# First norm's scale from a broadcast load, early products on zeros, first queries head by head, and gate products inside attention

### What is the reference?

```python
def first_block(x, ...):
    for i in range(DEPTH):                      # DEPTH = 2
        h = rmsnorm(x, norm_mix[i])
        x = x + (sliding_window_attention(h, ...) if i % 2 == 0 else short_gated_conv(h, ...))
        h = rmsnorm(x, norm_ffn[i])
        x = x + peer_ffn(h, peer_w_query[i], peer_sub_keys[i], peer_u[i], peer_v[i])

def peer_ffn(xn, w_query, sub_keys, expert_u, expert_v):
    q = (xt @ w_query).reshape(T, PEER_HEADS, 2, QUERY_HALF)
    s = jnp.einsum('thpd,hpnd->thpn', q, sub_keys)
    s_top, i_top = lax.top_k(s, PEER_TOPK)      # per half
    cand = s_top[:, :, 0, :, None] + s_top[:, :, 1, None, :]
    g_s, sel = lax.top_k(cand, PEER_TOPK)       # 16 of 256, gives idx
    g = jax.nn.softmax(g_s, axis=-1)
    a = jnp.einsum('td,thkd->thk', xc, jnp.take(expert_u, ic, axis=0))
    w = gc * jax.nn.gelu(a, approximate=False)
    return jnp.einsum('thk,thkd->td', w, jnp.take(expert_v, ic, axis=0))

# third layer's mixer
merged = (jax.nn.sigmoid(gate_a) * (y_a @ w_branch_a) + jax.nn.sigmoid(gate_b) * (y_b @ w_branch_b))
x = x + merged @ w_out
```

### What does the change do?

Four things are altered. The first layer's norm scale is loaded, already repeated on 128 partitions (512 KB), into ring slot 0, and the two norms of that layer's mixer use it in place of TensorE's products; the weights in the ring move up by one slot, and the small tensor of all scales is loaded later. TensorE starts with four products on a zeroed part of that slot. The first block of queries in steps 0, 1 and 5 is made head by head (q0a, q0b), with keys and top-k by head. In the third layer the gate products go between attention's chunks, and the late block's query and its three top-k stages are put at other places of step 5's dense part. Beside these, a norm signals each half of its columns, so that transposes of the first half can begin; the square-root function is used once on ScalarE ahead of the first feed-forward norm; and the waits on the identity load move.

```diff
@@ -117,14 +117,27 @@
       "y": 2.1, "x": 1.3, "dot": 1.32, "angles": 2.5, "load": 1.28, "hop": 0.06}
 
 
+BY_HEADS = (0, 1, 5)
+
+
 def parts_of(name):
 
-    return 1 if name[:2] in ("uq", "uk", "uv") else 4
+    return 1 if name[:2] in ("uq", "uk", "uv") else 2 if asks(name) and len(name) > 2 else 4
+
+
+def asks(name):
+
+    return name[0] == "q" and name[1:2].isdigit()
 
 
 def halved_top(s, b):
 
-    return ["0a", "0b"] if (s, b) == (0, 0) else [str(b)]
+    return ["0a", "0b"] if b == 0 and s in BY_HEADS else [str(b)]
...
     def taken(name, *before, table=None, **kw):
         return put("ACT", "take", name, US["take"], product(name, *before, **kw), table=table)
 
-    def attention(part, *before):
+    def attention(part, *before, gates):
...
             if c + 2 < n:
                 score[c + 2] = put("PE", "score", f"{part}_s{c + 2}", US["score"], *before)
+            for j in range(4 * c // n, 4 * (c + 1) // n):
+                gate = put("PE", "mm", gates, US["quarter"], part=j)
             av = put("PE", "av", f"{part}_s{c}", US["av"], turned(f"{part}_p{c}", probs))
+        put("ACT", "take", gates, US["take"], gate, table="sigmoid")
         return put("DVE", "end", part, US["end"] - 0.7, av, probs)
 
...
@@ -257,24 +273,39 @@
     def picked(step, b):
         put("PE", "key", f"key{b}", US["key"], (step, "take", f"q{b}", 0), step=step)
 
-    def best(step, b):
-        names = halved_top(step, b)
-        for name in names:
-            top = (step, "key", f"key{b}", 0)
-            for kind in ("topA", "topB", "topC"):
+    def best(step, b, kinds=("topA", "topB", "topC")):
+        for name in halved_top(step, b):
+            top = (step, "key", f"key{name}", 0)
+            if kinds[0] != "topA":
+                before = {"topB": "topA", "topC": "topB"}[kinds[0]]
+                top = (step, before, name, len(US[before]) - 1)
+            for kind in kinds:
                 for j, us in enumerate(US[kind]):
                     exp = [(step, "gate_exp", name, 0)] if (kind, j) == ("topC", 3) else []
-                    us = us / 2 + 0.1 if len(names) > 1 else us
+                    us = us / 2 + 0.1 if len(halved_top(step, b)) > 1 else us
                     top = put("DVE", kind, name, us, top, *exp, part=j, step=step)
                     if (kind, j) == ("topB", 2):
-                        put("ACT", "gate_exp", name, US["gate"] / len(names), top, table="exp", step=step)
+                        put("ACT", "gate_exp", name, US["gate"] / len(halved_top(step, b)), top, table="exp", step=step)
+
+    def asked_by_heads():
+
+        for name in ("q0a", "q0b"):
+            for j in range(2):
+                made = put("PE", "mm", name, US["quarter_T"], (s, "copy", "ffn1", 0), part=j)
+                if (name, j) == ("q0b", 0):
+                    put("PE", "key", "key0a", US["key"] / 2 + 0.1, taken)
+            taken = put("ACT", "take", name, US["take"] - 0.2, made)
+        put("PE", "key", "key0b", US["key"] / 2 + 0.1, taken)
 
     def late(n):
...
         for b in LATE[layer(s)][n:n + 1] * tile(s):
             put("ACT", "take", f"q{b}", US["take"], asked(s - 1, b), step=s - 1)
             picked(s - 1, b)
-            best(s - 1, b)
+
+    def late_best(n, *kinds):
+        for b in LATE[layer(s)][n:n + 1] * tile(s):
+            best(s - 1, b, kinds or ("topA", "topB", "topC"))
 
     first = normed("mix", (s - 2, "X", "", 0) if s >= TILES else ("x", s))
...
         x = out_products(f)
     else:
         for n in ("q", "k", "v", "lat"):
             kept = taken(n, first, us=US["lat_part"] if n == "lat" else None)
         put("DVE", "sq", "lat", US["lat"], kept)
         rope = put("DVE", "rope", "moba", US["rope2"], kept)
-        late(0)
+        gate = product("ga0", first)
         turned("moba_q", rope)
         moba = turned("moba_k", rope)
-        attention("moba", moba)
+        put("ACT", "take", "ga0", US["take"], gate, table="sigmoid")
+        attention("moba", moba, gates="ga1")
         norm = put("DVE", "norm", "lat", US["lat"], put("ACT", "root", "lat", 0.6, (s, "sq", "lat", 0), table="sqrt"))
         lat = turned("lat", norm)
         for n in ("uq0", "uq1", "uk", "uv"):
             up = taken(n, lat, us=US["small"] * (1 + (n == "uq0")))
         rope = put("DVE", "rope", "mla", US["rope3"], up)
-        for n in ("ga0", "ga1"):
-            taken(n, first, table="sigmoid")
+        late(0)
+        late_best(0, "topA")
         for n in ("mla_q0", "mla_q1", "mla_k0", "mla_k1"):
             mla = turned(n, rope)
-        for n in ("gb0", "gb1"):
-            taken(n, first, table="sigmoid")
-        end = attention("mla", mla)
+        taken("gb0", first, table="sigmoid")
+        end = attention("mla", mla, gates="gb1")
+        late_best(0, "topB")
         turns = [put("PE", "turn", n, US["turn"], end) for n in ("o0", "o1")]
         put("ACT", "copy", "o0", US["take"], turns[0])
...
@@ -316,6 +349,8 @@
             both = products([(s, f"{e}0"), (s, f"{e}1")], o, us=US["branch"])
             for n in range(2):
                 merged = put("DVE", "branch", f"{e}{n}", US["branches"] * (1 + (e == "brb")), both[n])
+            if e == "bra":
+                late_best(0, "topC")
         turned("mrg0", merged)
         x = out_products(turned("mrg1", merged))
...
         put("PE", "gain", "final", US["gain"], last)
 
     for i, b in enumerate(queries(s)):
-        if s == 0 and i > 0:
+        if i == 0 and s in BY_HEADS:
+            asked_by_heads()
+            continue
+        if s == 0 and i > 1:
             picked(s, b - 1)
         made = asked(s, b)
...
-            names.insert(4, names.pop(names.index("ups")))
+            names.insert(6, names.pop(names.index("ups")))
         for name in names:
             if name[0] != "q" or len(name) != 2:
...
                 block(s, f"q{b}")
                 out.append(("keys", s - 1, str(b), 0))
             if (s, name) == (0, f"qkv{QKV[0]}"):
-                out.extend([("x", 1, "", 0), ("const", 0, "", 0)])
+                out.extend([("x", 1, "", 0), ("gain", 0, "", 0), ("const", 0, "", 0)])
         for b in queries(s):
             if b not in LATE[layer(s)]:
...
@@ -497,7 +539,8 @@
 
 def slot_first(n):
 
-    return {0: [(1, "mm", "qkv0", 3)], 2: [(1, "mm", "qkv2", 3)], 4: [(1, "mm", "qkv1", 3)]}.get(n, [])
+    return {0: [(1, "norm", "mix", 0)], 1: [(1, "mm", "qkv0", 3)], 3: [(1, "mm", "qkv2", 3)],
+            5: [(1, "mm", "qkv1", 3)]}.get(n, [])
 
 
...
@@ -909,6 +952,9 @@
         o_of = {"win0": big[:, 0:BLK], "win1": big[:, BLK:2 * BLK], "moba0": big[:, 0:BLK], "mla0": big[:, BLK:2 * BLK]}
         latT = qT[:, 4:7, :]
 
+        mix_gain = ring[:, 0, 0:D]
+        zeros = ring[:, 0, D:D + BLK]
+
         y = [ps("y0"), ps("y1")]
         acc = [ps("acc0"), ps("acc1")]
...
         gain_in = sem("gain_in")
+        mix_gain_in = sem("mix_gain_in")
+        zeros_ready = sem("zeros_ready")
         lat_gain_in = sem("lat_gain_in")
         row_in = [sem(f"row_in{i}") for i in range(RING)]
...
@@ -985,7 +1033,7 @@
         for key in ORDER["PE"]:
             if key[1] == "turn":
                 tp_order.append((key[0], key[2]))
-            elif key[1] == "gain" and (key[0], key[2]) != (1, "mix"):
+            elif key[1] == "gain":
                 tp_order += [(key[0], key[2], 0), (key[0], key[2], 1)]
...
@@ -1006,8 +1054,6 @@
             return tp[tp_index[s, name] % 2]
 
         def gain_bank(s, which, half):
-            if (s, which) == (1, "mix"):
-                return y[half]
             return tp[tp_index[STEPS - 1 if which == "final" else s, which, half] % 2]
...
@@ -1032,6 +1078,8 @@
                 elif what == "gain":
                     sp.dma_start(gain[0:8 * (2 * LAYERS + 1), :], gains.rearrange("a (c n) -> (a c) n", n=P))\
                         .then_inc(gain_in, 16)
+                elif what == "mix_gain":
+                    sp.dma_start(mix_gain, gains[0:1, :].broadcast_to([P, D])).then_inc(mix_gain_in, 16)
                 elif what == "ident":
                     sp.dma_start(id_s[:], ident).then_inc(ident_in, 16)
...
@@ -1079,10 +1127,12 @@
                 if n >= RING:
                     slot_done(pool, n - RING)
                 elif n == 0:
+                    pool.wait_ge(h_ready.sem, h_ready.count(1, "mix"))
+                elif n == 1:
                     pool.wait_ge(acc_done.sem, acc_done.count(1, ("qkv0", 3)))
-                elif n == 2:
+                elif n == 3:
                     pool.wait_ge(acc_done.sem, acc_done.count(1, ("qkv2", 3)))
-                elif n == 4:
+                elif n == 5:
                     pool.wait_ge(acc_done.sem, acc_done.count(1, ("qkv1", 3)))
                 nc.gpsimd.indirect_dma_start(
...
 
             def gain_rows(s, which):
-                if (s, which) == (0, "mix"):
-                    pe.wait_ge(ident_in, 16)
+                if (s, which) == (0, "ffn"):
```

(116 more changed lines are left out.)

11 lines of the change are left out of this document (2 added, 9 removed).

### What did one profiled run look like?

How to read it: one execution, slowest core, us unless ns; L and a number is a source line. 1 busy time by engine, 2 the same in 40 slices (tenths; PEclk the granted TensorE clock), 3 DMA queues, 4 the chain that set the end, 5 groups by cost and what they waited for, 6 DMA issues and landing times.

```text
span 2327.3 us, 21061 instructions
## 1 busy us (share of the span) xinstructions
PE 1854.6 (80%) x6238; PEld 949.4 (41%) x6238; DVE 1665.8 (72%) x3580; ACT 934.2 (40%) x2670; POOL 897.8 (39%) x772
## 2 busy tenths in 40 slices
PE   8978878877888777888877777887877788888876
PEld 5534344522654246445423333532433336422222
DVE  3388777778857776778877766787777767786445
ACT  3244673335323331344343552344255623444333
POOL 0143445324523443434335433244344333344342
PEclk8999989988999979999999989898998899999999
DMA  7199999999999999999999999999999999999998
GB/s 304 66 421 420 421 408 422 421 417 412 413 420 419 420 402 421 421 419 420 417 418 408 417 417 421 417 421 396 421 421 414 414 422 420 373 421 421 421 422 332
DMA packets 133656, 937.02 MB, mean 403 GB/s; under 512 B 15726, under 2 KB 16294, under 8 KB 21158
## 3 DMA queue, kind: packets, MB, share of 16 engines
q0 software_dynamic: 110592, 805.36, 83.7%
q1 hardware_dynamic: 22950, 130.33, 13.6%
HBM read 934.58 MB, written 1.05 MB: 402 GB/s over the span
## 4 chain that ended last, share of the span: by engine, by line
DMA 55%; PE 20%; DVE 9%; ACT 8%; issue 5%; POOL 2%; SPq 0%; DVEq 0%; ACTq 0%; POOLq 0%
DMA ring<-in_uv,idx 54%; PE y L1309 12%; DVE ring L1717 4%; PE acc L1188 4%; POOL ring L1087 2%; PE acc L1181 2%; ACT diag L1485 2%; DVE x L1708 2%; ACT wgt L1475 1%; ACT L1472 1%; ACT ge L1472 1%; DMA wbuf<-in_wts 1%; PE tp L1237 1%; DMA wkeep<-in_wts 1%; ACT L1462 1%
## 5 line engine op out<-in xcount | busy, mean ns | idle before, releaser
L1309 PE MATMUL y<-ring,diag 128*128 128x512 f32 x2268 | 1171.4, 650 | 383.9 <-ACT diag L1485 376.1
L1087 POOL DMA_INDIRECT ring<-in_uv,idx x768 | 897.6, 1169 | 1406.2 <-PE y L1309 913.0
L1717 DVE CUSTOM_DVE_ANT_0 ring<-ring,h 128x1024 f32<-128x1024 f32 x768 | 938.1, 1222 | 465.5 <-DMA ring<-in_uv,idx 462.5
L1309 PEld LDWEIGHTS y<-ring,diag 128*128 128x128 f32 x2268 | 417.2, 201 | 1041.2 <-ACT diag L1485 684.2
L1472 ACT ACTIVATE ge<-a 128x1 f32<-128x1 f32 x768 | 155.1, 202 | 1172.1 <-DVE a L1717 1170.9
L1708 DVE SCALAR_TENSOR_TENSOR x<-ring,wgt,x 128x1024 f32<-128x1024 f32 x201 | 257.8, 1283 | 94.1 <-ACT wgt L1475 92.6
L1475 ACT ACTIVATE wgt<-ge,gate 128x1 f32<-128x1 f32 x768 | 226.2, 294 | 25.0
L1485 ACT ACTIVATE diag<-id_s,wgt 128x128 f32<-128x128 f32 x567 | 227.7, 402 | 18.5
L1188 PE MATMUL acc<-wbuf,fT 128*128 128x512 f32 (+1 forms) x320 | 142.4, 594 | 14.4 <-DMA wbuf<-in_wts 12.2
L1181 PE MATMUL acc<-fT,wbuf 128*128 128x128 f32 x1024 | 122.8, 279 | 10.0 <-DMA wbuf<-in_wts 10.0
L1181 PEld LDWEIGHTS acc<-fT,wbuf 128*128 128x128 f32 x1024 | 121.8, 196 | 21.9 <-issue 21.9
(11 more groups left out here) (179 smaller groups left out, 1202.9 us busy)
## 6 DMA issues: line engine op xcount, KB each, us to landing
wbuf<-in_wts SPq DMA_DIRECT2D x76, 1024.0 KB, 11.1
wkeep<-in_wts SPq DMA_DIRECT2D x22, 1024.0 KB, 18.7
ring<-in_uv,idx POOLq DMA_INDIRECT x768, 12.8
ring<-in_wts SPq DMA_DIRECT2D x6, 1024.0 KB, 9.3
caches<-in_wts SPq DMA_DIRECT2D x6, 1024.0 KB, 10.9
kbuf<-in_keys SPq DMA_DIRECT2D x24, 256.0 KB, 12.1
wbuf<-in_wts SPq DMA_DIRECT2D x4, 832.0 KB, 10.7
wbuf<-in_wts SPq DMA_DIRECT2D x2, 768.0 KB, 14.3
```

The lines of the kernel that those rows point to most:

```text
L1087: nc.gpsimd.indirect_dma_start(ring[:, n % RING, :], None, uv[layer(s)], bass.IndirectOffsetOnAxis(ap=idx[:, tile(s), k:k + 1], axis=0),). ...
L1309: mm = nc.tensor.matmul(y[half][:], diag[:, (d - 1) % DIAGS, :], ring[:, n % RING, D + half * BLK:D + (half + 1) * BLK], start=(k == y_end ...
L1717: ins = v.tensor_tensor_reduce(u, u, h[:, tile(s), :], 1.0, 0.0, ALU.mult, ALU.add, a[:, c:c + 1])
```

### How fast was the old version?

| | before |
|---|---|
| median of 3 runs | 2328.91 us (2328.66 to 2329.48) |
| profiled execution | 2329.32 us, span 2327.3 us, granted TensorE clock 0.94 |
| busy: PE, DVE, ACT, POOL | 80%, 72%, 40%, 39% |
| DMA | 937.02 MB, mean 403 GB/s; gathers 805.36 MB, 83.7% of the 16 engines' span |
| chain that ended last | DMA 55%, PE 20%, DVE 9%, ACT 8%, issue 5% |
| GB/s in 40 slices of 58.2 us | 304, 66, then 421 or close; 402, 408, 396 and 373 in slices 15, 23, 28 and 35; 332 in the last |

### What did the forecast say?

Once gathers run, DMA engines at about 421 GB/s set the pace, so time is the opening, the stream and its holes. About 12.4 us from the opening and 4 us at step 5, 16.4 us in all, gave 2312.5 us (2306 to 2320).

### Did it help?

Change in run time: -0.42%.

The changed kernel takes 2319.59 us, the median of five runs (2317.46 to 2320.90), against 2328.78 us before (six runs). The ratio is 0.9958, with a 95% interval from 0.9946 to 0.9970: faster by 0.42%. One further run, a slow one of 2796.91 us at a granted clock of 0.595, is left out. The profiled execution took 2319.59 us, with a span of 2317.6 us and a granted clock of 0.941.

A forecast was written before the change was run, and what follows sets the result against it.

The forecast's parts named there:

- the products of query, key and value would begin 5.4 us earlier: Opening: with the scale loaded, the norm follows its square sum, so these products, begun at 14.88 us, start 5.4 us earlier.
- products on zeros would move the slow stretch of TensorE ahead, for 2 us: Opening: first products come 0.88 us apart, later ones 0.40 us; zero products move most of that stretch ahead, about 2 us.
- the larger load costs little, since the products outlast their weights: Opening: the 512 KB more of load costs little, because the products last longer than the loading of their weights.
- the two terms: Opening: query-key-value products beginning 5.4 us earlier, and zero products moving the slow stretch ahead, about 2 us.
- a table load of 1.28 us and half a norm, 0.5 us, leave the chain: Before the first gather: the 1.28 us table load ahead of the feed-forward norm goes; the halved norm gives about 0.5 us.
- queries by heads bring 3.2 us at the start: First queries, 7.40 us whole: first head needs half, its keys wait behind a quarter of the second head's products; 3.2 us.
- about 4 us of the gap ahead of step 5 come back: GpSimd's 10.49 us wait at 1990 us lost 6.6 us of transfer; queries by heads and earlier dense part recover about 4.
- the late block's top-k might come too late and cost eight slots: Step 5's dense part: top-k comes after gathers used up their indices; eight slots of 2.5 us lost, about 2333 us.
- the 12.4 us forecast for the opening: Before the first gather: sum of earlier products, zero products, table load, halved norm and queries by heads, about 12.4 us.

### Why was the prediction right, and where its sum was wrong?

The kernel became faster because the first gather is issued 7.78 us earlier: at 96.95 us instead of 104.73 us. The span shrank by 9.7 us, so that accounts for four fifths of it. Behind the first gather the DMA engines run at about 421 GB/s almost throughout, and what the opening gives is kept to the end: the 257th gather is 7.67 us earlier than before, the last one 9.35 us. The forecast of 2312.5 us (2306 to 2320 us) had the direction and the cause right, but took away 16.4 us where about 9 came: 2328.78 to 2319.59 us, at the upper end of the range.

- **That the products of query, key and value would begin 5.4 us earlier: right.** They begin at 9.57 us instead of 14.88 us. With the load of the scale row but without the zeros they began at 10.22 us, so the load gave most of it.
- **That products on zeros would move the slow stretch of TensorE ahead, for 2 us: right for the first block, and mostly lost behind it.** Before, the first six of these products took 5.3 us; now 16 take 7.13 us. In both kernels the profile shows a granted clock of 1.00 while the slow products run, the first six of these before and the first ones on zeros now. The 0.88 and 0.40 us read for the two rates are stretches divided by all products in them; these products themselves came 0.85 and 0.43 us apart. With the zeros left out the blocks ended at 33.05 us; of four executions with them and the same loads, one ended later (34.81 us) and three earlier by 0.4 to 1.4 us.
- **That the larger load costs little, since the products outlast their weights: this step failed.** The first block now ends 8 us earlier and its successor's weights are not there. TensorE waited 2.40 us for them and then made 8 products in 5.10 us, at a granted clock of 0.67 (0.50 from 20.50 to 22.40 us). So the blocks ended only 3.64 us earlier than before, out of the 7.4 us that the two terms had promised. The two parts hardly add up: without the zeros the blocks ended at 33.05 us, with the zeros but the scale row made by TensorE again at 33.44 us, and with both at 34.81 us in this trace; in three further runs with both, where the wait was 0.8 to 2.0 us and no slow stretch came behind it, at 31.66 to 32.69 us. So part of this shortfall, the slow stretch, is there in some executions and not in others; the late weights are there in each. It was not mainly the 512 KB: the second block's weights were issued at 10.52 us, behind nine small loads, and 10.22 us before the change. With these small loads put behind the weights, the wait vanished, the blocks ended at 30.90 us, and the kernel took 2315.99 us. The Trainium skill says, in "TensorE: Matmul & The Clock Gate", section "HAM oscillation — how this bites in real kernels", that a TensorE left waiting for a DMA transfer can fall back to half its clock. This trace agrees: behind the wait of 2.40 us the clock was granted at 0.67 over 5.10 us, at the half level within it, and the first products came 0.85 us apart. Behind waits of 0.8, 1.59 and 2.0 us, in three other runs, it stayed at 1.00.
- **That a table load of 1.28 us and half a norm, 0.5 us, leave the chain: the terms failed, both.** From the end of the output products to the first query products it took 7.27 us before and 7.26 us after. TensorE was given products of the next tile to fill the norm's time, 3.63 us of them; before, they ended 0.5 us after the norm was ready, and now they hold TensorE 1.7 us beyond it (80.06 against 78.33 us). With half as many fillers the transposes started 0.06 us after the norm was ready, and the stretch from the output products to the first gather was 1.47 us shorter. The rows, before and after, are the end of the output products (where a scale row's transposes begin), the norm and the transposes behind the fillers:

```profile
79.00 1.98 PE tp L1125 x16
...
84.61 0.87 PE tp L1237 x8
```

```profile
82.74 1.41 DVE L1546 SCALAR_TENSOR_TENSOR h<-x,st,tp 128x512 f32<-128x512 f32 x2
```

```profile
76.92 1.41 DVE L1615 SCALAR_TENSOR_TENSOR h<-x,st,tp 128x512 f32<-128x512 f32 x2
```

- **That queries by heads bring 3.2 us at the start: right.** From the first query products to the first gather it took 18.46 us before and 15.23 us after. With the second head's products put first, 2.58 us of these 3.23 us were gone; the rest came from the halved key products and copies. That the size was met so closely is in part luck: the reason given, three quarters of the 7.40 us of products ahead of the first keys, is worth 1.8 us (the products there took 5.60 us), and about 1.4 us came from terms that were not named, a copy that now runs beside products and keys of one head instead of two.
- **That about 4 us of the gap ahead of step 5 come back: right for the gap, too large for the time.** The wait for the first indices fell from 10.49 to 3.27 us, and the slice there went from 373 to 404 GB/s, worth 4.3 us. But little of it reached the end: the last gather is issued 9.35 us earlier than before, 1.6 us more than the opening's 7.78 us, and on the mean of sixteen gathers the lead was 9.2 us just ahead of step 5 and 10.2 us at the end. The two slices behind step 5's start fell from 421 to 414 and 415 GB/s, with shortfalls such as 308 GB/s from 2025 to 2030 us; why they arose was not settled. Of the two causes named, queries by heads and an earlier dense part, queries by heads were not one: with step 5's block of queries whole, no wait for its indices was left and the kernel took 2317.55 us. That the rearranged dense part did it is argued by exclusion, not shown by a run of its own.
- **That the late block's top-k might come too late and cost eight slots: it did not.** Before step 5's first row, no gather of the late block waited for its indices.
- **Two changes that the forecast did not price.** Before, GpSimd also waited 15.27 us, until 455.23 us, for the first indices of step 1. That wait is gone and brought nothing: in the kernel before the DMA engines moved 415 to 431 GB/s all through it. And the 0.90 us between the query-key-value blocks and the end of the output products came by no term of the forecast.

These are the last gather of both kernels and the rate around step 5's start (columns: busy times of PE, PEld, DVE, ACT and POOL, granted clock, DMA share, GB/s), first of the kernel before:

```profile
2303.29 0.94 POOL L1087 DMA_INDIRECT ring<-in_uv,idx  x1 [1.55 <-PE y L1309]
```

```profile
1985.00:1990.00 5.00, 4.71 (x10) 1.35 (x8) 4.30 (x5) 2.04 (x6) 0.00 (x0) 1.00 0.43 177
1990.00:1995.00 5.00, 3.52 (x8) 1.54 (x9) 4.40 (x23) 1.80 (x6) 3.29 (x4) 1.00 0.50 161
```

Then of the kernel after, where step 5's first gather is issued at 1973.47 us:

```profile
2293.94 0.94 POOL L1137 DMA_INDIRECT ring<-in_uv,idx  x1 [1.55 <-PE y L1365]
```

```profile
1985.00:1990.00 5.00, 3.92 (x24) 2.77 (x22) 4.97 (x18) 1.46 (x6) 0.94 (x1) 1.00 1.01 423
1990.00:1995.00 5.00, 4.41 (x16) 2.50 (x17) 4.20 (x8) 4.68 (x8) 1.63 (x1) 1.00 0.90 374
1995.00:2000.00 5.00, 5.00 (x20) 2.81 (x19) 3.63 (x13) 2.67 (x10) 2.67 (x3) 1.00 0.95 293
...
2025.00:2030.00 5.00, 5.00 (x11) 2.05 (x10) 4.33 (x5) 2.16 (x7) 3.09 (x3) 0.88 0.84 308
```

### What carries over to other kernels?

When a serial opening is shortened at its head, ask of each later link what it was only just covering: here the weights' place in the load queue and the filler products both became the wait, and took back 5.5 us of the 12.4 us forecast for the opening. Adding gains of separate parts needs a check that each part's successor is ready at the new time; two parts that each end the blocks some 5 us earlier alone gave between 3.6 and 6.8 us together. Order loads by when their reader will now need them, not by when it did. A wait of the engine that issues transfers is worth only what the transfers lose in it: 15.27 us at full rate were worth nothing.

### What did the runs show of the hardware?

- The granted clock of the profile was 1.00 while TensorE's first products came 0.85 us apart instead of 0.43 us (the first four of the eight on zeros took 3.44 us, all eight 5.69 us). Spacing of products tells more there than the granted clock.
- A wait of 2.40 us behind 7.13 us of full work was followed by a stretch at 0.67 over 5.10 us, with 0.50 (half of full speed) inside it; waits of 0.8, 1.59 and 2.0 us were not. The same part of the program showed both in different executions, which fits the spread of 3.4 us among the changed kernel's runs, though no run timed without a profile shows its waits.
- Issuing nine small loads took the queue from 3.56 to 10.48 us, and the second block of weights, 2 MB, waited behind them.
